# The addition of the second choice's results for two of three token tiles, moved from VectorE to GpSimd

### Which function is being tuned?

```python
for l in range(DEPTH):
    ...                                    # mixer, then a residual and a layer norm
    x = _layer_norm(DN_ALPHA * x + _moe(x, w_router, b_router, w_e_gate[l], w_e_up[l], w_e_down[l]),
                    ln_g[l, 1], ln_b[l, 1])

def _moe(x, ...):                          # gates[t, e] is zero but for the token's two experts
    for e in range(N_EXPERTS):
        hid = jax.nn.silu(xt @ wg[e]) * (xt @ wu[e])
        y = y + gates[:, e:e + 1] * (hid @ wd[e])
```

### Which lines change?

GpSimd, at the end of each expert stage, adds `yy[1]` to `yy[0]` for tiles 1 and 2. VectorE waits for that sum before its first pass over either tile and leaves out the second pass; for tile 0 it does both passes as before.

```diff
@@ experts_pool, after the last scatter
             scatter(last)
+            for t in (1, 2):
+                pool.wait_ge(S[f"yy_in{t}"], 32 * (l + 1))
+                pool.tensor_tensor(yy[0][0:SZ[t], t, :], yy[0][0:SZ[t], t, :], yy[1][0:SZ[t], t, :], ALU.add).then_inc(S["yy_sum"], 1)
@@ experts_dve, after the last chunk
             for t in range(3):
                 z = SZ[t]
                 dve.wait_ge(S[f"yy_in{t}"], 32 * (l + 1))
+                if t:
+                    dve.wait_ge(S["yy_sum"], 2 * l + t)
                 link(dve.scalar_tensor_tensor(x[0:z, t, :], x[0:z, t, :], ALPHA, yy[0][0:z, t, :], ALU.mult, ALU.add))
-                link(dve.tensor_tensor(x[0:z, t, :], x[0:z, t, :], yy[1][0:z, t, :], ALU.add))
+                if not t:
+                    link(dve.tensor_tensor(x[0:z, t, :], x[0:z, t, :], yy[1][0:z, t, :], ALU.add))
                 dve.bn_stats(stat[0:z, t, 0, :], x[0:z, t, 0:512])
                 link(dve.bn_stats(stat[0:z, t, 1, :], x[0:z, t, 512:1024]))
                 tile_norm(dve, link, 2 * l + 1, M["lngb"], t)
```

More of the change, by code:

```diff
@@ L432, in build @@
                  plan_in yy_in0 yy_in1 yy_in2 yy_asked cw_in u_set pe_met x_kept xg_clear
-                 os_half""".split()
+                 os_half yy_sum""".split()
         S = {n: sem(n) for n in names}
```

### What did one profiled run look like?

How to read it: one execution, slowest core, us unless ns; L and a number is a source line. 1 busy time by engine, 2 the same in 40 slices (tenths; PEclk the granted TensorE clock), 3 DMA queues, 4 the chain that set the end, 5 groups by cost and what they waited for, 6 DMA issues and landing times.

```text
span 1229.3 us, 13787 instructions
## 1 busy us (share of the span) xinstructions
PE 1041.1 (85%) x4580; PEld 487.4 (40%) x4581; DVE 425.8 (35%) x959; ACT 183.6 (15%) x374; POOL 146.7 (12%) x254
## 2 busy tenths in 40 slices
PE   5999879459998999479999999998991899899880
PEld 4644544423332333154554655544451333333320
DVE  1998644621111111343524434351235111111116
ACT  1013340111111111111211112110010111111110
POOL 1012100120110010011303122020002101100100
PEclk9999889569998999779999999998985999999995
DMA  9713372928999999872837628269331689999934
GB/s 333 278 53 118 104 283 108 380 76 325 418 422 421 421 423 391 284 257 102 301 127 257 239 91 337 69 237 386 156 150 69 248 325 422 421 422 423 422 145 132
DMA packets 81935, 325.03 MB, mean 264 GB/s; under 512 B 8679, under 2 KB 17575, under 8 KB 73557
## 3 DMA queue, kind: packets, MB, share of 16 engines
q1 hardware_dynamic: 59469, 259.69, 53.7%
q0 software_dynamic: 16800, 47.96, 10.8%
q10 hardware_dynamic: 5616, 16.71, 4.1%
HBM read 301.04 MB, written 35.23 MB: 274 GB/s over the span
## 4 chain that ended last, share of the span: by engine, by line
PE 66%; DMA 19%; DVE 8%; issue 2%; SPq 2%; ACT 2%; POOL 1%; ACTq 0%; POOLq 0%; DVEq 0%
PE ps L1821 15%; PE ps L1736 14%; DMA scratch<-in_w_e_up_dram 9%; PE ps L1760 6%; DMA ring<-in_w_e_down_dram 6%; PE ps L2175 5%; PE ps L2076 5%; PE ps L1867 4%; PE ps L1859 2%; PE ps L2030 2%; SPq L554 2%; PE ps L2097 1%; DMA ring<-in_w_in_a_dram 1%; PE ps L2086 1%; PE ps L1679 1%
## 5 line engine op out<-in xcount | busy, mean ns | idle before, releaser
L1736 PE MATMUL ps<-ring,scratch 128*64 128x512 f32 x768 | 179.2, 621 | 17.2 <-DMA ring<-in_w_e_up_dram 11.2
L1821 PE MATMUL ps<-xT,ring 128*128 128x320 f32 x640 | 180.2, 441 | 1.5 <-ACT xT L861 0.8
L1821 PEld LDWEIGHTS ps<-xT,ring 128*128 128x128 f32 x640 | 122.5, 193 | 59.9 <-issue 12.0
L1344 DVE SCALAR_TENSOR_TENSOR scratch<-scratch,ps 64x512 f32<-64x512 f32 x38 | 28.4, 747 | 323.7 <-ACT scratch L887 323.7
L1736 PE MATMUL ps<-scratch 128*64 128x512 f32 x448 | 103.0, 614 | 10.8 <-DMA scratch<-in_w_e_up_dram 9.5
L1736 PEld LDWEIGHTS ps<-ring,scratch 128*64 128x64 f32 x768 | 55.8, 143 | 122.5 <-issue 109.9
L1760 PE MATMUL ps<-ring,scratch 128*64 128x512 f32 x384 | 87.1, 595 | 6.9 <-DMA ring<-in_w_e_down_dram 5.2
L1439 DVE SCALAR_TENSOR_TENSOR scratch<-scratch 128x256 f32<-128x256 f32 x240 | 74.8, 389 | 0.4 <-DVE scratch L1420 0.2
L887 ACT ACTIVATE scratch<-ps 64x512 f32<-64x512 f32 x38 | 22.4, 590 | 284.7 <-PE ps L1736 284.7
L1736 PEld LDWEIGHTS ps<-scratch 128*64 128x64 f32 x448 | 32.2, 141 | 70.8 <-issue 60.2
L2175 PE MATMUL ps<-ring,scratch 128*128 128x512 f32 x128 | 58.2, 617 | 0.8 <-issue 0.8
(11 more groups left out here) (342 smaller groups left out, 1044.6 us busy)
## 6 DMA issues: line engine op xcount, KB each, us to landing
ring<-in_w_e_gate_dram SPq DMA_DIRECT2D x22, 2048.0 KB, 19.8
ring<-in_w_e_up_dram SPq DMA_DIRECT2D x22, 2048.0 KB, 25.0
ring<-in_w_e_down_dram SPq DMA_DIRECT2D x22, 2048.0 KB, 29.4
scratch<-in_w_e_gate_dram SPq DMA_DIRECT2D x10, 2048.0 KB, 23.2
scratch<-in_w_e_up_dram SPq DMA_DIRECT2D x10, 2048.0 KB, 28.0
scratch<-in_w_e_down_dram SPq DMA_DIRECT2D x10, 2048.0 KB, 34.2
ring<-in_w_in_c_dram SPq DMA_DIRECT2D x8, 2048.0 KB, 11.9
ring<-in_w_in_a_dram SPq DMA_DIRECT2D x5, 2048.0 KB, 21.6
```

The costliest lines, as they stand in the source:

```text
L1344: dve.scalar_tensor_tensor(hid[HALF[hf], :], sg[HALF[hf], :], tabf[HALF[hf], bass.ds(i, 1), 2], ps[HALF[hf], B_GU + hf, :], ALU.mult, ALU. ...
L1736: ins = pe.matmul(ps[HALF[hf if j else 1 - hf], B_GU + hf, :], xgT[:, k, HALF[hf]], e_slot(3 * n + j)[:, k * D_FF:(k + 1) * D_FF], start=k ...
L1821: ins = pe.matmul(bank(j)[:, 0:TOK], w[:, k, k0:k0 + P], xT[:, k, :], start=k == 0, stop=k == KD - 1)
```

### How fast was the old version?

| what | value |
|---|---|
| time before, median of 3 runs (lowest to highest) | 1231.81 us (1231.64 to 1235.53) |
| the profiled execution | 1231.35 us, span 1229.3 us |
| TensorE matmuls busy | 1041.1 us, 85% of the span |
| VectorE busy | 425.8 us, 35% |
| ScalarE busy | 183.6 us, 15% |
| GpSimd busy | 146.7 us, 12% |
| chain that ended last, by engine | TensorE 66%, DMA 19%, VectorE 8%, issue 2%, ScalarE 2%, GpSimd 1% |

### What happened to the run time?

The kernel needs nearly the same time, 0.22% more.

| what | before | after |
|---|---|---|
| median of 20 runs each, compared run against run | 1233.86 us | 1236.82 us |
| ratio after to before, 95% interval | | 1.0022 (1.0012 to 1.0032) |
| the profiled execution, its span | 1231.35 us, 1229.3 us | 1232.54 us, 1230.6 us |

The changed kernel is slower: 0.0022 x 1233.86 us is 2.7 us, with an interval of 1.5 to 3.9 us. (With 20 runs the kernel before has a median 2 us above that of its first three.)

The account below looks back on a forecast made before the run. The prediction took VectorE's chain to set the time after both stages. Gains of 2.5 us (second stage) and 1.9 us (first), less 0.2 us, made 4.2 us: 1227.6 us, range 1226.0 to 1230.8 us.

Parts of the forecast that it names:

- VectorE's chain sets the time after both expert stages: After both expert stages: VectorE's passes lie on the path; one 1.26 us pass fewer in tiles 1 and 2 gives 5.0 us.
- the whole 2.5 us: After the second stage: tile 1's sum is ready some 5 us after tile 0 began, wanted after 6.81 us; 2.5 us gained.
- 0.6 us is lost to a late sum: After the first stage: tile 1's sum is there at 519.7 us, wanted at 519.15 us; 1.9 us of gain remains.
- a sum takes about 2.9 us: GpSimd's time for one sum, estimated between a 0.95 us fill of 128x1024 and 4.5 us, eight times a 128x128 row.
- the state loads, which go out later: After the first stage: state loads go out 3 us later, expected to be hidden.
- The way to slower: Both stages: VectorE's passes take twice as long beside 9 us of sums, losing 4.5 us against 2.5; 1235.8 us; slower: 0.08.

### Why was the prediction wrong?

The prediction was 1227.6 us, 4.2 us faster, in a range of 1226.0 to 1230.8 us; the change is 2.7 us slower (1236.82 us against 1233.86 us, ratio 1.0022, 1.0012 to 1.0032). Below, a pass is one VectorE instruction over a tile, a sum is one of the four additions that GpSimd took over, and a stage's chain is the stretch from VectorE's first pass over the loaded tiles to the end of its last.

The main cause: VectorE's passes over two tensors in the on-chip memory and GpSimd's instructions that read it did not run at the same time. In the profile of the changed kernel four passes beside the sums took 3.05, 1.70, 2.55 and 3.05 us where each takes 1.28 us alone; that is 5.2 us more for the four, and it ate the 5.0 us of the passes that were taken away. With those passes left out and no sums at all the kernel became 5.1 us faster; with the passes kept and the sums made beside them for nobody it became 9.3 us slower, although no work was added to VectorE (in the profile 5.7 us of longer passes, and one wait of 2.31 us for a sum). With GpSimd filling memory in place of each sum, for about as long, which writes and does not read, the passes kept 1.28 us and the time was 1233.72 us against 1232.76 us, no measurable difference.

The Trainium skill, "SBUF — State Buffer", section "Who interferes with whom", states this: VectorE and GpSimd share a pair of memory ports as an exclusive lock, taken for a whole instruction, and a VectorE instruction with two inputs from that memory contends with a GpSimd instruction that reads it, not with one that only writes. The traces here agree, with 3.05 us for a pass beside a sum, 1.28 us beside a fill and 0.68 us for statistics with one input beside a sum.

The kernel before had rows of this already. Early in its trace GpSimd does small multiplications while VectorE runs the passes of a convolution, which read two tensors (L1439); a multiplication and a pass beside it, and a pass while GpSimd is idle:

```profile
71.95 0.45 POOL L783 TENSOR_TENSOR scratch<-scratch 128x128 f32<-128x128 f32 x1
71.95 0.72 DVE L1439 SCALAR_TENSOR_TENSOR scratch<-scratch 128x256 f32<-128x256 f32 x1
...
76.18 0.47 DVE L1439 SCALAR_TENSOR_TENSOR scratch<-scratch 128x256 f32<-128x256 f32 x1
```

A pass of 0.47 us took 0.72 us there. The GpSimd row from which the prediction worked out the length of a sum (128x128 in 0.56 us) stands in the same few microseconds, and the prediction names no row of VectorE beside it.

Point by point:

- That VectorE's chain sets the time after both expert stages, so that four passes are worth 5.0 us: right, 5.1 us with the passes left out (3.1 to 7.0 us).
- That the second stage brings "the whole 2.5 us", since the sum is ready before it is wanted: this is the step that failed. The sum was ready in time in the profile, and it was paid for in VectorE's own passes, which took 1.27 and 1.77 us longer. The prediction priced the sums only by when they end, put what they do to VectorE's passes beside them at nothing, and took the length of those passes from rows in which GpSimd was idle. With the change in the second stage alone the time was 0.7 us above before (-0.9 to +2.3 us).
- That after the first stage 0.6 us is lost to a late sum: the mechanism was another one: two passes were 1.77 and 0.42 us longer, and VectorE did not wait. With the change in the first stage alone the time was 0.6 us above before (-0.7 to +2.1 us).
- That a sum takes about 2.9 us, between a fill of 128x1024 and eight times an "addition" of 128x128 (by the kernel's source that row is a multiplication): a little high; 2.33 us where it began with no pass under way, and about 2.2 us once a pass that it stood for was over. The Trainium skill, "GPSIMD Engine Reference", section 3.1, has a measured 4497 ns for an addition over 2048 elements; half of that, 2.25 us, is an estimate for 1024 elements, and these sums agree with it.
- That the state loads, which go out later (525.25 us instead of 521.18 us), are hidden: right as far as the profiles show. From the first matmul of the next mixer to VectorE's first pass after the second stage it is 670.67 us before (534.74 to 1205.41 us) and 670.84 us after (535.37 to 1206.21 us), one execution of each.
- The way to slower, that the two engines hinder each other in the on-chip memory, at 1235.8 us: this mechanism is what happened. It stood beside the sum as a rival, with a chance of 0.08 for slower by over 0.3%, and no row had been read for it. The measured 0.22% lies in the band of 0.3% either way, to which the prediction gave 0.39, but for a reason that it had not given: a gain of 5.1 us and a cost of nearly 8 us that all but cancel. That the rival's time came near is in part luck. It made the kernel 4.0 us slower, where 2.7 us was measured, and two of its terms were off against each other: it took sums of 4.5 us, twice as long as they are, and passes at half speed, where the passes stood until the sum was over, and the sum in turn stood until a pass under way was over.

What stays open is part of the size. The two chains of the changed kernel's profiled execution are together only 0.17 us longer than before, and the measured difference is 1.5 to 3.9 us. That execution, at 1232.54 us, was the second fastest of 20. What a sum costs hangs on when the loads of tile 1 land: with the change in the first stage alone, where two passes stood for 1.71 and 1.77 us, that stage's chain was 0.95 us longer than before, and it was 0.34 us shorter in the profile of the whole change. Where GpSimd began 5.3 to 5.8 us after tile 0, instead of 3.1 to 5.1 us, VectorE also waited for it: 2.31 us in one stage with the sums made for nobody, 1.01 us in one where GpSimd copied a tensor instead, 0.50 us in one where it filled memory. That the usual execution of the changed kernel has more of both is argued from these, not shown. The two halves measured apart fit it: 9.3 us of cost with the passes kept and 5.1 us of gain without the sums leave 4.2 us (3.0 us by the chains), against the 2.7 us measured, each half known to about 2 us.

### What carries over to other kernels?

Before work is moved to GpSimd beside VectorE, look at the VectorE passes that will run at the same time: here, where they read two tensors from the on-chip memory and the moved work read it too, the two took turns, and a sum of 2.2 us on GpSimd cost more than the pass of 1.26 us that it freed. Beside passes that read one tensor, as the layer norm's statistics here (0.68 us with and without a sum), or with GpSimd work that only writes, as fills made in place of the sums (passes of 1.28 us), the two ran side by side. Such a change can be priced by making the moved work run for nobody beside the unchanged kernel: here that alone cost 9.3 us, and 5.1 us was to be won. The trace of the unchanged kernel can also be searched for places where the two engines already work at once.

### What did the runs show of the hardware that was not expected?

- The standstill appears in the trace as a longer instruction, not as idle time: a pass of 1.28 us is drawn with 3.05 us, so VectorE's busy time hardly moved (425.8 us before, 426.1 us after) although four passes had been taken from it, and in that trace no wait shows the loss.
- Neither engine goes first by right: the one that had begun finished. With the change in the first stage alone, a sum that began 0.43 us before a pass kept 2.33 us while the pass took 2.99 us, and the next sum, begun during that pass, took 2.82 us. In the changed kernel a pass that began with a sum kept 1.21 us while the sum took 3.43 us.
- One input on GpSimd's side is enough: with GpSimd copying one tensor in place of each sum, passes took 1.75 and 1.94 us instead of 1.28 and 1.22 us. Fills of 0.95 us left the passes beside them at 1.28 and 1.29 us.
- A sum over 64 partitions takes as long as one over 128: 3.43 us less a pass of 1.21 us leaves 2.2 us, and a sum over 128 partitions that began with no pass under way took 2.33 us. Two fills took 1.95 us over 64 partitions and 1.96 us over 128.
